# Decoder step: the first RMSNorm taken by token, the ones products ahead of x, the order of the first loads

**Profiler page.** How to read it: one execution, slowest core, us unless ns; L and a number is a source line. 1 busy time by engine, 2 the same in 40 slices (tenths; PEclk the granted TensorE clock), 3 DMA queues, 4 the chain that set the end, 5 groups by cost and what they waited for, 6 DMA issues and landing times.

```text
span 1698.6 us, 18668 instructions
## 1 busy us (share of the span) xinstructions
PE 1401.0 (82%) x7663; PEld 787.2 (46%) x7663; DVE 545.8 (32%) x1239; ACT 186.0 (11%) x416; POOL 30.7 (2%) x66
## 2 busy tenths in 40 slices
PE   6997998999999985686668689999998559666767
PEld 4764244336666542243233257777654224323324
DVE  4634664674322222022022223461232102202222
ACT  0233111112002000000000031210200000000001
POOL 2101000000000000000000000000000000000000
PEclk9997776888999998797798899999999889879879
DMA  6320867979483699999999995536379999999994
GB/s 200 112 87 7 307 243 281 368 273 342 131 359 126 254 423 429 428 428 428 429 428 429 429 400 190 177 106 248 140 294 427 428 427 427 429 429 429 428 428 204
DMA packets 101341, 532.82 MB, mean 314 GB/s; under 512 B 6409, under 2 KB 24009, under 8 KB 76365
## 3 DMA queue, kind: packets, MB, share of 16 engines
q1 hardware_dynamic: 97472, 526.25, 76.6%
q10 hardware_dynamic: 3360, 5.09, 1.0%
q0 software_dynamic: 448, 0.62, 0.2%
HBM read 492.45 MB, written 39.49 MB: 313 GB/s over the span
## 4 chain that ended last, share of the span: by engine, by line
PE 62%; DMA 28%; DVE 5%; issue 2%; ACT 2%; SPq 1%; DVEq 0%; ACTq 0%
DMA arena<-in_moe_w_up 26%; PE bank L789 23%; PE bank L1076 10%; PE bank L1098 5%; PE bank L1056 3%; PE bank L1111 3%; PE bank L974 2%; PE bank L923 2%; PE bank L929 1%; PE bank L983 1%; PE bank L1084 1%; SPq L368 1%; DVE arena L1427 1%; PE bank L731 1%; DMA arena<-in_state_mlstm_C 1%
## 5 line engine op out<-in xcount | busy, mean ns | idle before, releaser
L1076 PE MATMUL bank<-arena,hT 128*32 128x512 f32 x2048 | 267.3, 681 | 189.5 <-DMA arena<-in_moe_w_up 178.1
L789 PE MATMUL bank<-hT,arena 128*128 128x288 f32 x1024 | 258.4, 414 | 6.1 <-DVE hT L1256 4.6
L1076 PEld LDWEIGHTS bank<-arena,hT 128*32 128x32 f32 x2048 | 75.8, 123 | 367.3 <-issue 366.9
L789 PEld LDWEIGHTS bank<-hT,arena 128*128 128x128 f32 x1024 | 196.6, 193 | 62.3 <-issue 5.1
L1589 DVE TENSOR_TENSOR arena<-arena,bank 64x512 f32<-64x512 f32 x32 | 22.1, 692 | 527.2 <-ACT arena L672 527.2
L1056 PE MATMUL bank<-arena 128*128 128x128 f32 (+1 forms) x864 | 153.8, 308 | 1.2 <-DVE arena L1564 0.9
L1098 PE MATMUL bank<-arena 128*32 128x512 f32 x1024 | 131.6, 660 | 21.2 <-DVE arena L1593 21.2
L1056 PEld LDWEIGHTS bank<-arena 128*128 128x128 f32 (+1 forms) x864 | 117.3, 187 | 48.7 <-issue 14.4
L789 PE MATMUL bank<-arena 128*128 128x288 f32 x512 | 129.1, 411 | 0.0
L789 PEld LDWEIGHTS bank<-arena 128*128 128x128 f32 x512 | 96.9, 191 | 31.2 <-issue 3.5
L672 ACT ACTIVATE arena<-bank 64x512 f32<-64x512 f32 x32 | 18.8, 588 | 752.1 <-PE bank L1076 752.1
(11 more groups left out here) (339 smaller groups left out, 1082.8 us busy)
## 6 DMA issues: line engine op xcount, KB each, us to landing
arena<-in_moe_w_gate SPq DMA_DIRECT2D x64, 2048.0 KB, 29.9
arena<-in_moe_w_up SPq DMA_DIRECT2D x64, 2048.0 KB, 31.9
arena<-in_moe_w_down SPq DMA_DIRECT2D x64, 2048.0 KB, 24.6
arena<-in_state_mlstm_C SPq DMA_DIRECT2D x32, 1024.0 KB, 8.3
out_C_s<-arena SPq DMA_DIRECT2D x32, 1024.0 KB, 10.2
arena<-in_mlstm_w_up SPq DMA_DIRECT2D x8, 2048.0 KB, 10.2
arena<-in_cmlp_w_in SPq DMA_DIRECT2D x8, 2048.0 KB, 17.7
arena<-in_mlstm_w_down SPq DMA_DIRECT2D x4, 2048.0 KB, 18.5
```

Source lines behind the costliest of these rows:

```text
L789: ins = mm(B[m % 4][:, 0:NT], w[:, k, 128 * i:128 * i + 128], rhs(k), start=(k == 0), stop=(k == kt - 1))
L1076: ins = mm(B[j][CAP * i:CAP * i + CAP, :], xq[h][:, k, CAP * e:CAP * e + CAP], w[i][:, k, :], start=(k == 0), stop=(k == KD - 1), skip_gro ...
```

**Timings so far.**

| | before |
|---|---|
| median of three runs | 1699.43 us |
| profiled execution, own time | 1700.31 us |
| its span | 1698.6 us |
| mean granted TensorE clock | 0.892 |
| TensorE busy | 1401.0 us (82%) |
| VectorE busy | 545.8 us (32%) |
| ScalarE busy | 186.0 us (11%) |
| chain that ended last | PE 62%, DMA 28%, DVE 5%, issue 2%, ACT 2% |

**Reference program.**

```python
def rms_norm(x, g, eps=1e-6):
    return x * lax.rsqrt(jnp.mean(x * x, axis=-1, keepdims=True) + eps) * g

h = rms_norm(x, p['norm_mix'][0])
xm, z = jnp.split(h @ p['mlstm_w_up'][0], 2, axis=-1)   # 1024 -> 2 x 2048
...   # conv, q/k/v, mLSTM with its state C, down projection, x += ...
x = x + hier_moe(rms_norm(x, p['norm_ffn'][0]))         # 32 experts, top 2 of one group
...   # layer 1: chunked gMLP mixer and a second hier_moe, final norm
```

**Patch.** Each token tile is squared on ScalarE with a sum along its row (`accum_out`), beside the transposes; the square root and reciprocal are taken on one column for each token tile. Three products with the identity as the moving operand spread the reciprocal over all partitions into bank 3, after the fifth group of transposes. A dummy square root runs on ScalarE before x. Eighteen products with ones run on TensorE ahead of the transposes. The sync queue issues one vector and the first up page before the other vectors; the transposes of those vectors move behind the first up tile. Some semaphores are merged, which renumbers waits.

```diff
@@ sync queue
-                sp.dma_start(xtok[0:n, j, :], src).then_inc(s("x_landed"), 16)
-            sp.dma_start(gpk[:], ...).then_inc(s("gpk_landed"), 16)
-            for name, n in vec_rows:
...
+                sp.dma_start(xtok[0:n, j, :], src).then_inc(s("x_landed" if j else "x_landed0"), 16)
...
+            load_rows(*vec_rows[0]).then_inc(s("gmix_landed"), 16)
+            load("up", 0, w_up[:, :, 0:512], k8(page("up", 0)))
+            for name, n in vec_rows[1:]:
+                load_rows(name, n).then_inc(s("vec_landed"), 16)
+            sp.dma_start(gpk[:], ...).then_inc(s("gpk_landed"), 16)
...
-            for j in range(3):
+            for j in range(1, 3):
                 load("up", j, w_up[:, :, 512 * j:512 * j + 512], k8(page("up", j)))
@@ GpSimd
+            pool.memset(onesb[:], 1.0).then_inc(s("consts"), 1)
             link(pool.memset(ident[:], 0.0))
@@ ScalarE
-            act.wait_ge(s("consts"), 6)
-            norm(0)
+            act.wait_ge(s("consts"), 7)
+            act.activation(small[0:1, 60:61], small[0:1, 61:62], ACT.Sqrt)
+            for j, (_, n) in enumerate(TOK):
+                act.wait_ge(s("x_landed" if j else "x_landed0"), 32 if j else 16)
+                act.activation(xsq[0:n, j, :], xtok[0:n, j, :], ACT.Square, accum_out=xss[0:n, j:j + 1]).then_inc(s("xss"), 1)
+            act.wait_ge(s("xss"), 3)
+            act.activation(xstd, xss, ACT.Sqrt, bias=eps6, scale=1.0 / D).then_inc(s("std"), 1)
             for i in range(2):
                 get(rbias[:, i, 0:G], ...)
@@ TensorE
+            def keep_busy(bank, n):
+                for _ in range(n):
+                    mm(B[bank][:, :], onesb[:], onesb[:, 0:1].to_broadcast([P, 512]), start=True, stop=True)
...
+            keep_busy(7, 18)
+            pe.wait_ge(s("consts"), 2)
...
             for k in range(KD):
...
+                if k == 2:
+                    pe.wait_ge(s("gmix_landed"), 16)
+                    tr(B[2][:, 0:16], raw_vec[0:16, 0, :], ident[0:16, 0:16])
+                if k == 4:
+                    pe.wait_ge(s("xrstd"), 1)
+                    for j, (t0, n) in enumerate(TOK):
+                        ins = mm(B[3][:, t0:t0 + n], xrstd[0:n, j:j + 1].to_broadcast([n, P]), ident[0:n, 0:n],
+                                 start=True, stop=True)
+                    ins.then_inc(s("raw_tr"), 1)
-            tr(B[2][:, 0:128], raw_vec[:, 0, :], ident[:])
-            tr(B[2][:, 128:192], raw_vec[0:64, 1, :], ident[0:64, 0:64]).then_inc(s("raw_tr"), 1)
-            for k in range(KD):
-                sum_squares(0, k)
             def small_weights():
-                pe.wait_ge(s("std"), 1)
+                pe.wait_ge(s("vec_landed"), 16 * (len(vec_rows) - 1))
+                tr(B[7][:, 192:320], raw_vec[:, 0, :], ident[:])
+                tr(B[7][:, 320:384], raw_vec[0:64, 1, :], ident[0:64, 0:64])
@@ VectorE
             for k in range(KD):
                 dve.wait_ge(s("x_tr"), k + 1)
                 copy(xT[:, k, :], B[k % 2][:, 0:NT]).then_inc(s("xT"), 1)
-                tt(hT[:, k, :], xT[:, k, :], xT[:, k, :], ALU.mult).then_inc(s("sq"), 1)
+                if k == 3:
+                    dve.wait_ge(s("std"), 1)
+                    dve.reciprocal(xrstd, xstd).then_inc(s("xrstd"), 1)
...
-            norm(0)
+            dve.wait_ge(s("xT"), KD)
+            for k in range(KD):
+                stt(hT[:, k, :], xT[:, k, :], vecs[:, NORM[0] + k:NORM[0] + k + 1], B[3][:, 0:NT], ALU.mult, ALU.mult) \
+                    .then_inc(s("h_norm"), 1)
```

More of the change, by code:

```diff
@@ L114, in build @@
         gfold = small[:, 50:58]
+        xss, xstd, xrstd = small[:, 20:23], small[:, 23:26], small[:, 26:29]
         placew = small[:, 38:50]
@@ L218, in build @@
         sqx = at(arena, 0, KD, NT)
+        xsq = at(arena, 0, 3, D)
         ytok = at(arena, 0, 3, D)
@@ L298, in _, with load_rows @@
                 src = A["x_prompt"][0, t0:t0 + n, :] if j < 2 else A["x_sample"].rearrange("b s n -> (b s) n")
-                sp.dma_start(xtok[0:n, j, :], src).then_inc(s("x_landed"), 16)
-            sp.dma_start(gpk[:], A["norm_ffn"].rearrange("i (p k) -> p i k", k=KD)).then_inc(s("gpk_landed"), 16)
-            for name, n in vec_rows:
+                sp.dma_start(xtok[0:n, j, :], src).then_inc(s("x_landed" if j else "x_landed0"), 16)
+            def load_rows(name, n):
                 c0 = V[name]
@@ L305, in _ @@
                 flat = a if len(a.shape) == 1 else a.rearrange({2: "a b -> (a b)", 3: "a b c -> (a b c)"}[len(a.shape)])
-                sp.dma_start(raw_vec[r0:r0 + n, half, :], flat.rearrange("(r p) -> r p", p=P)) \
-                    .then_inc(s("vec_landed"), 16)
+                return sp.dma_start(raw_vec[r0:r0 + n, half, :], flat.rearrange("(r p) -> r p", p=P))
+            load_rows(*vec_rows[0]).then_inc(s("gmix_landed"), 16)
+            load("up", 0, w_up[:, :, 0:512], k8(page("up", 0)))
+            for name, n in vec_rows[1:]:
+                load_rows(name, n).then_inc(s("vec_landed"), 16)
+            sp.dma_start(gpk[:], A["norm_ffn"].rearrange("i (p k) -> p i k", k=KD)).then_inc(s("gpk_landed"), 16)
             def load_z(j):
                 load("z", j, w_up[:, :, 2048 + 512 * j:2560 + 512 * j], k8(page("z", j)))
-            for j in range(3):
+            for j in range(1, 3):
                 load("up", j, w_up[:, :, 512 * j:512 * j + 512], k8(page("up", j)))
@@ L393, in _ @@
                                  A["cmlp_b_s"].rearrange("o g t -> o (g t)").to_broadcast([P, CG * P])) \
-                        .then_inc(s("bs_landed"), 16)
+                        .then_inc(s("ws_landed"), 16)
             for j in range(4):
@@ L405, in _ @@
             sp.dma_start(gfinal, A["norm_final"].rearrange("(o d) -> o d", o=1).to_broadcast([P, D])) \
-                .then_inc(s("gf_landed"), 16)
+                .then_inc(s("gpk_landed"), 16)
             for j in range(2):
@@ L443, in _ @@
             pool.memset(gt[0:96, 0, :], 0.0).then_inc(s("consts"), 1)
-            pool.memset(onesb[:], 1.0).then_inc(s("consts"), 1)
-            pool.wait_ge(s("consts"), 3)
+            pool.wait_ge(s("consts"), 4)
             pool.wait_ge(s("raw_out"), 2)
@@ L456, in _ @@
             pool.wait_ge(s("bd"), 12)
-            pool.memset(qz, 0.0).then_inc(s("qz_zero"), 1)
+            pool.memset(qz, 0.0).then_inc(s("consts"), 1)
             n_in = A["state_mlstm_n"][0].rearrange("b h d -> h b d")
@@ L495, in _ @@
             pool.wait_ge(s("ws_out"), 2)
-            keep(wsT, [[0, CG], [1, P]], 0, -1).then_inc(s("ws_masked"), 1)
+            keep(wsT, [[0, CG], [1, P]], 0, -1).then_inc(s("consts"), 1)
             pool.wait_ge(s("v_norm"), 3)
@@ L518, in _, with norm @@
             get(gb[:, 1:2], A["mlstm_b_fg"].rearrange("o h -> h o"))
+            def norm(n):
+                act.wait_ge(s("ss"), n // 2)
+                act.activation(stdv, B[7][:, 0:NT], ACT.Sqrt, bias=eps6, scale=1.0 / D).then_inc(s("std"), 1)
+            act.wait_ge(s("consts"), 7)
[5 more added lines that the diff above has]
+            act.activation(xstd, xss, ACT.Sqrt, bias=eps6, scale=1.0 / D).then_inc(s("std"), 1)
             for i in range(2):
@@ L521, in _ @@
                 get(rbias[:, i, G:36], A["moe_b_re"][i:i + 1].rearrange("o g e -> o (g e)").to_broadcast([P, NE]))
-            def norm(n):
-                act.wait_ge(s("ss"), n // 2 + 1)
-                act.activation(stdv, B[7][:, 0:NT], ACT.Sqrt, bias=eps6, scale=1.0 / D).then_inc(s("std"), 1)
-            act.wait_ge(s("consts"), 6)
-            norm(0)
             for m in range(KI + 1):
@@ L554, in _ @@
             act.wait_ge(s("gate_part"), KI)
-            act.wait_ge(s("consts"), 8)
+            act.wait_ge(s("consts"), 9)
             for n in range(3):
@@ L565, in _ @@
             act.wait_ge(s("gates_act"), 4)
-            act.wait_ge(s("consts"), 2)
+            act.wait_ge(s("consts"), 3)
             act.activation(gt[0:4, 3, :], gt[0:4, 4, :], ACT.Ln, bias=ones[0:4, 0:1]).then_inc(s("gates_act"), 1)
@@ L718, in _ @@
                 act.activation(hT[:, k, :], xT[:, k, :], ACT.Square).then_inc(s("sq"), 1)
-            act.wait_ge(s("ss"), 3)
+            act.wait_ge(s("ss"), 2)
             act.activation(lgT[64:65, :], B[7][64:65, 0:NT], ACT.Sqrt, bias=eps6[64:65], scale=1.0 / D) \
@@ L728, in sum_squares @@
             def sum_squares(n, k):
-                pe.wait_ge(s("sq"), KD * n + k + 1)
+                pe.wait_ge(s("sq"), KD * (n - 1) + k + 1)
                 ins = mm(B[7][:, 0:NT], ones[:], (hT, sqx)[n == 2][:, k, :], start=(k == 0), stop=(k == KD - 1),
@@ L734, in sum_squares @@
                     ins.then_inc(s("ss"), 1)
+            def keep_busy(bank, n):
+                for _ in range(n):
+                    mm(B[bank][:, :], onesb[:], onesb[:, 0:1].to_broadcast([P, 512]), start=True, stop=True)
             pe.wait_ge(s("consts"), 1)
-            pe.wait_ge(s("x_landed"), 48)
```

(55 more changed lines are left out.)

**Forecast.** The prediction took a serial chain from x to the first up product, not a busy engine, to bound the kernel's start. Terms 10 + 1 - 0.6, about 10.5 us gained and carried to the end, gave 1689 us, between 1682 and 1697.

**Outcome.** Run time stayed within half a per cent, down by 0.42%.

The changed kernel takes 1690.86 us (median of 15 runs, 1684.86 to 1694.21) against 1697.83 us for the kernel before (15 runs, 1693.66 to 1702.66). The ratio is 0.9958, 95% interval 0.9946 to 0.997: faster by 0.42%, about 7 us. The profiled execution has a span of 1689.8 us.

A forecast was written before the change was run, and what follows sets the result against it.

The forecast's parts named there:

- within 0.5%: Whole kernel: the outcome class for a time within 0.5% of the kernel before, chance 0.29.
- faster by over 0.5%: Whole kernel: the outcome class for a gain of more than 0.5%, chance 0.66.
- the chain from x to the first product: Kernel start: serial path of transposes, squares, root, reciprocal and scaling, said to hold the first up product until 26.74 us.
- The norm's own steps: Before the up products: token squares 1.1 us each, reciprocal near 12.2, spreading about 1 us, first normalised tile near 16.3.
- Taking the squares off VectorE should also quicken the eight groups of transposes: Transposes of x at the start: the eight groups, 6.93 us before, should run faster; no size given.
- Up products begin at about 16.7: Start of the up stage: tile near 16.3, first page landed at 15 to 17 us, so 10 us gained.
- Without the idle stretch ahead of it I give back 1 us more: First up output tile: 5.81 us before against 4.0 us a tile, claimed to gain 1 us more.
- The forecast's strongest way to lose: Up stage: filler brings the lower clock, 15 further tiles lose 27 us, net 1716 us; slower had chance 0.05.
- The small-weight transposes: Behind the first up tile: the vector transposes moved there were claimed to cost 0.6 us.
- 10 + 1 - 0.6: Sum to the kernel's end: earlier up start 10 us, first tile 1, moved vector transposes minus 0.6; about 10.5 us gained.

**Why the prediction was right in direction and range, and wrong in two terms.**

The main cause of the result is the norm: with the sums of squares taken by token on ScalarE and a dummy root ahead of x, the ones products that summed the squares (6.05 us), the table load (1.28 us) and the reciprocal over 288 columns (1.95 us) leave the chain between x and the first up product. That product starts at 18.65 instead of 26.74 us. With the old norm put back, and the early page and the ones products ahead of x kept, it starts at 25.26 us, the up stage ends at 97.25 us against 97.15 before the change, and the ratio returns to 0.9983 (0.9969 to 0.9997). So 6.61 of the 8.09 us at the start go with the norm. The other 1.48 us stay with the rest of the change: two transposes of the vectors are out of the way (0.41 and 0.30 us in the kernel before), and the first nine transposes and the products that sum the squares (5.59 instead of 6.05 us) ran faster. Neither of the two other parts brought anything by itself to the changed kernel: without the ones products ahead of x the ratio is 0.996, with the first up page issued behind the vectors again 0.9955, both within the interval of the change itself (0.9946 to 0.997).

The forecast was 1689 us, within 1682 to 1697; 1690.86 us was measured, 0.42% faster, so it fell in the class "within 0.5%", which had been given 0.29, and not in the likelier "faster by over 0.5%". That the time lies within 2 us of the forecast is in part luck: the gain was 6.97 us and not about 10.5, but the kernel before came out at 1697.83 us in fifteen runs, 1.6 us below the 1699.43 us of three runs from which the forecast started. Point by point:

- That in the kernel before the chain from x to the first product bounds the start, and that the gain is carried to the end, held. The end of the up stage moved by 6.67 us and the medians by 6.97 us.
- The norm's own steps were sized well. The token squares took 1.04 us each, estimated 1.1 (from 0.38 us for 256 columns alone one would get 1.5, in proportion); the reciprocal started at 11.90, estimated to be done at 12.2. The spreading products took 1.78 us instead of 1, and the last copies and the first scaled tile came about 1.3 us later than said (17.6 instead of 16.3), because the clock had fallen to half: with the page issued late, in an execution where the granted clock still read 1.00 there, the spreading took 1.04 us and the last nine transposes 1.77 instead of 2.65.
- "Taking the squares off VectorE should also quicken the eight groups of transposes" did not hold by itself. In the kernel before 24 transposes took 6.93 us, 0.29 each; with the squares on ScalarE but no products ahead of x the first nine took 2.62 us, 0.29 each again. With the eighteen products ahead of x they took 1.75 us, 0.19 each.
- "Up products begin at about 16.7" failed. They began at 18.65 us, because the first up page landed at 18.61 us. The estimate of 15 to 17 had started from the middle one of three pages (about 24 us) and credited the first page's earlier place in the queue. But the first page of the kernel before, issued at 7.35 us, took the shortest of the three landings, 11.3 us, and so was there at an estimated 18.7 us, unnoticed behind a norm that lasted to 26.74. Moving its place back in the changed kernel changed the start by 0.09 us. What held the page was the small loads of the other queue: with these issued later the page was there by 13.7 us. In the changed kernel the DMA share stands near 1 from 8 us on, but the rate from 12 to 14 us is 204 GB/s, and 391 GB/s at 22 to 24 us. The Trainium skill says, in "DMA: Bandwidth & Descriptors", under "Issuing engines are not separate DMA queues", that transfers started by the scalar and the sync engine run on the same 16 DMA engines and interleave; the traces agree, as the sync queue's page came 4.9 us sooner when the ScalarE queue's loads were issued later.
- "Without the idle stretch ahead of it I give back 1 us more" failed in sign. The first tile took 7.03 us, 1.22 us more than before, not 1 us less. TensorE had worked from 1.07 to 6.59 us, then idled for 1.6 us until x, paused again for the reciprocal (0.93 us) and for the page (2.16 us); the granted clock fell to 0.50 at about 11 us and rose only at about 24.5 us. With ones products in all these gaps, the clock stayed at 1.00 and the tile took 4.04 us. The forecast's strongest way to lose was that the filler products bring the lower clock; it came where the filler left gaps, of which only the one ahead of x (1.6 us) lies before the fall. Nor did it cost the fifteen other tiles anything: a low stretch of about 3.4 us stands in them too (31.3 to 34.8 us), but the kernel before has the same (37.0 to 40.4 us), and the 240 products took 60.10 us against 60.07 us. The Trainium skill, in "TensorE: Matmul & The Clock Gate", under "What's actually happening", calls the slow state the default, which activity releases; the two traces agree, at 0.50 with the idle gaps and 1.00 with none.
- The small-weight transposes cost 4.70 us (25.68 to 30.38) against 4.53 us before (32.55 to 37.08): 0.17 us more, not 0.6.

The terms as measured: 8.09 gained at the start, 1.22 lost in the first tile, 0.17 in the transposes, 6.70 us in all. The forecast sum was 10 + 1 - 0.6, about 10.5. The late page took 1.95 of it (18.65 less 16.7), about 1 us of which the slowed chain would have taken without it (first scaled tile at 17.6 us), and the clock in the first tile 2.2 (1 plus 1.22); the transposes gave 0.4 back.

A table of all kernels puts the end of the up stage (start plus duration of the 240 products, of one execution each) beside two measures of the whole: the ratio's distance from 1 times 1,698 us, and the difference of the medians.

| kernel | end of up stage, us, against 97.15 | ratio, in us | medians, us |
|---|---|---|---|
| changed | 90.48, -6.7 | -7.1 | -7.0 |
| old norm put back | 97.25, +0.1 | -2.9 | -1.4 |
| no ones products ahead of x | 89.58, -7.6 | -6.8 | -7.1 |
| page behind the vectors | 89.80, -7.4 | -7.6 | -6.4 |
| TensorE kept busy | 88.37, -8.8 | -12.1 | -10.0 |
| small weights later | 94.57, -2.6 | -2.9 | -4.4 |

By the ratio four of six agree with the stage within 1 us; the old norm and the busy TensorE lie about 3 us lower, the stage's figure just outside the interval of the first and within that of the second. By the medians all six agree within 2 us. No cause of these differences was sought.

**What to carry to other kernels.**

At a kernel's start, shortening one chain hands the start to the next thing that lands: look up when the first weight page would be there, and count what all queues load before it, not only its own. A load moved out of the way must still arrive before its own user, or the wait only changes its place. Here filler in the gaps up to the real products kept TensorE's clock up, while filler that ended 1.6 us ahead of x changed the start by 0.17 us and the time by nothing that the runs can tell.

**What was not expected of the hardware.**

The granted clock reads 1.00 at the start even where TensorE works at half speed. This is the ones products of the kernel before, by stretch of 1 us (busy time of PE and PEld with counts, granted clock, DMA share, GB/s):

```profile
17.00:18.00 1.00, 1.00 (x3) 0.70 (x3) 1.00 1.07 393
...
20.00:21.00 1.00, 1.00 (x6) 0.79 (x5) 1.00 1.04 383
```

Three matmul instructions in one microsecond and six in another stand under the same 1.00; the column first moved when the clock later fell. The kernel without ones products ahead of x reads 1.00 through its first tile too, which took 6.31 us, where the tile at the full clock took 4.04. In these traces, until a fall has been recorded, the rate of like products tells the level, not the column.

The low stretch outlasts the idle time: in the changed kernel TensorE worked without a pause from 18.65 us, and the granted clock was back at 1.00 only at about 24.5 us; in the kernel before, from 26.74 to about 30.2 us.

A low stretch also came without idle time. Behind the small transposes of the changed kernel TensorE went on to the up products, busy for the whole of each stretch, and the granted clock was down to 0.50 again from about 31.3 us:

```profile
28.00:30.00 2.00, 2.00 (x25) 1.93 (x24) 1.99 (x10) 0.00 (x0) 2.00 (x3) 1.00 0.75 279
...
32.00:34.00 2.00, 2.00 (x6) 1.43 (x5) 2.00 (x3) 0.00 (x0) 2.00 (x3) 0.50 0.00 0
```

Beyond the up stage, the rest of the span differs between single profiled executions by up to 11 us (from 1595.9 us in the kernel with the late small weights to 1606.6 us with the old norm, span less the end of the up stage), more than the whole effect. The stage and the medians could be compared, single spans could not.
